# An encoder layer on eight cores: GpSimd's work reordered, a third gather slot, gate products ahead of the last convolution chunk, rows of the next sequence between the last residual tiles

### What does this kernel compute?

```python
h = rms_norm(x, norm1_g);  z = h @ w_in          # 1024 -> 3584 columns
gates = sigmoid(z[..., 1536:] + b_gate)           # 2 x 1024 columns
v = z[..., :512] * sigmoid(z[..., 512:1024])
v = depthwise_conv31(v) + conv_b
y_conv = silu(layer_norm(v)) @ w_conv_out
y_pool = pooled(u=z[..., 1024:1536], windows=(2, 4, 8, 16)) @ w_pool * pool_scale
x = x + (gates[..., :1024] * y_conv + gates[..., 1024:] * y_pool) @ w_out
h = rms_norm(x, norm2_g)
aff = softmax(h @ w_router)                       # 16 experts
val, idx = top_k(aff per expert, 256)             # each expert picks 256 of 2048 rows
ye = (silu(h[idx] @ w_gate) * (h[idx] @ w_up)) @ w_down * val
x = x.at[idx].add(ye)
x = x + sigmoid(rms_norm(x, norm3_g) @ w_pg + b_pg) * rms_norm(p @ w_ple)
out = rms_norm(x, final_g)
```

### What was edited?

GpSimd: in each sequence the DMAs issued behind the fourth chunk's reload (`Wout` or `PTS`, and three or more `convert` calls) move behind the roots of the LayerNorm. The gather buffers become three, so the gather of expert ex + 2 is issued where that of ex + 1 was. The bf16 weights of the `CONV` experts are loaded by ScalarE's queue one expert ahead, not by SP's. TensorE: two pairs of gate products are placed ahead of the convolutions of chunk 3, two more among the transposes; the pairs of the first block then run ahead of the branch products, in two sets of PSUM banks, under a semaphore of their own (`gp`). The boundary between the sequences: six row tiles of the next sequence instead of four are loaded at tile 12, in buffers that no longer overlap the residual tiles, and squared and normalised one per residual tile. The search: the candidate is made from a lower value computed while TensorE sums.

```diff
-    XT = [at(k, "xtA%d" % i, [128, D], F32) for i, k in enumerate((166, 142, 146, 182, 150, 154, 158, 162))]
+    XT = [at(k, "xtA%d" % i, [128, D], F32) for i, k in enumerate((166, 142, 146, 182, 186, 170, 150, 154))]
...
-    xg = [em.take("xg%d" % sl, [128, 4, HW], F32) for sl in range(2)]
+    xg = [em.take("xg%d" % sl, [128, 4, HW], F32) for sl in range(3)]
...
                 if s == 0 and n == 12:
                     e.wait_ge(sem["mg"], 32)
-                    for m in range(16, 20):
+                    for m in range(16, 22):
                         load_a(m)
...
-                if s == 0 and n >= 12:
+                if s == 0 and 12 <= n < 14:
                     e.wait_ge(sem["x1s%d" % (n % 4)], 16 * (n // 4 + 1))
-                    load_a(20 + n - 12)
+                    load_a(22 + n - 12)
...
         for ex in range(NE):
             if ex in CONV:
-                for c12 in range(NST):
-                    load_w(ex + 1, c12)
-                if ex == CONV[0]:
-                    e.wait_ge(sem["wcv"], 32 * 3 * len(CONV))
-                for m in range(3):
-                    e.wait_ge(sem["eu" if m < 2 else "dn"], 8 * (ex - 1))
-                    e.dma_start(out=WE[ex % 2][m][:], in_=W16[m][nconv(ex), :, :].rearrange("(k p) f -> p k f", p=128)).then_inc(sem["wb%d" % m], 16)
                 continue
-            for c12 in range(NST if ex - 1 in CONV else 0, 12):
+            for c12 in range(12):
                 load_w(ex, c12)
...
# GpSimd, second sequence (the first alike, with Wout and three conversions)
             else:
-                for i in range(4):
+                for i in range(3):
                     e.wait_ge(sem["v2"], 16 * (4 + i + 1))
                     convert(7 + i)
...
-                e.dma_start(out=PTS, in_=p_in, max_dma_last_dim=2048).then_inc(sem["ptc"], 16)
-                for pos in range(11, 13):
-                    convert(pos)
             pool_block(s, 3, 0)
...
                 e.tensor_tensor(out=lrs[:, ln], in0=lrs[:, ln], in1=mhalf[:, 0:8], op=ALU.pow).then_inc(sem["lnr"], 1)
+            e.wait_ge(sem["v2"], 16 * (4 * s + 4))
+            if s == 0:
+                e.dma_start(out=Wout[:].rearrange("p k c -> p (k c)"), in_=w_out).then_inc(sem["wol"], 16)
+                for pos in range(3):
+                    convert(pos)
+            else:
+                e.dma_start(out=PTS, in_=p_in, max_dma_last_dim=2048).then_inc(sem["ptc"], 16)
+                for pos in range(10, 13):
+                    convert(pos)
...
         def gather(ex):
-            sl = ex % 2
-            if ex >= 2:
-                e.wait_ge(sem["trg"], 4 * (ex - 1))
+            sl = ex % 3
+            if ex >= 3:
+                e.wait_ge(sem["trg"], 4 * (ex - 2))
...
         for ex in range(NE):
-            if ex >= 1 and ex + 1 < NE:
-                gather(ex + 1)
+            if ex >= 1 and ex + 2 < NE:
+                gather(ex + 2)
...
# TensorE
-            for g in range(4):
-                conv(s, 3, g)
-
             def gate_products(b, j):
...
-                if J % 32 >= 1:
-                    e.wait_ge(sem["gsa"], 2 * J - 1)
-                mm8(2, 12 + j, b).then_inc(sem["gc"], 1)
-                if J % 32 >= 1:
-                    e.wait_ge(sem["gsa"], 2 * J)
-                mm8(3, 20 + j, b).then_inc(sem["gc"], 1)
+                bank = 4 if b == 0 and j % 2 == 1 else 2
+                back = 2 if b == 0 else 1
+                if J % 32 >= back:
+                    e.wait_ge(sem["gsa"], 2 * (J - back) + 1)
+                mm8(bank, 12 + j, b).then_inc(sem["gp"], 1)
+                if J % 32 >= back:
+                    e.wait_ge(sem["gsa"], 2 * (J - back) + 2)
+                mm8(bank + 1, 20 + j, b).then_inc(sem["gp"], 1)
...
             gate_products(0, 0)
+            gate_products(0, 1)
+            for g in range(4):
+                conv(s, 3, g)
             for g in range(4):
...
                     r.then_inc(sem["ltr"], 1)
+                if g % 2 == 1:
+                    gate_products(0, 2 + g // 2)
...
                 for j in range(8):
-                    if b + j > 0:
+                    if b >= 1:
                         gate_products(b, j)
                     branch_products(b, j)
+                    if b == 0 and 1 <= j < 5:
+                        gate_products(0, j + 3)
...
# ScalarE
+        def load_converted(ex):
+            if ex == CONV[0]:
+                e.wait_ge(sem["wcv"], 32 * 3 * len(CONV))
+            for m in range(3):
+                e.wait_ge(sem["eu" if m < 2 else "dn"], 8 * (ex - 1))
+                e.dma_start(out=WE[ex % 2][m][:], in_=W16[m][nconv(ex), :, :].rearrange("(k p) f -> p k f", p=128)).then_inc(sem["wb%d" % m], 16)
...
         for ex in range(NE):
+            if ex + 1 in CONV:
+                load_converted(ex + 1)
...
# VectorE
             for m in range(12, 16):
                 add_x(n0 + m)
-                if s == 0 and m == 14:
-                    tile_a(16)
-                    tile_a(17)
-                if s == 0 and m == 15:
-                    tile_a(18)
-                x1_norm(n0 + m)
+                if s == 0 and m >= 13:
+                    tile_a(m + 3)
                 if s == 0 and m == 15:
                     tile_a(19)
-                    for jp in range(1, 4):
-                        evac_a(4, jp)
+                x1_norm(n0 + m)
...
         for bit in range(1, 24):
-            count(ALU.is_ge)
-            rstep(e.tensor_scalar(out=tmpT[:], in0=total, scalar1=CAP - 0.5, scalar2=0.5 if bit < 23 else 1.0, op0=ALU.is_ge, op1=ALU.subtract))
-            rstep(e.scalar_tensor_tensor(out=candT[:], in0=tmpT[:], scalar=steps[:, bit - 1:bit], in1=candT[:], op0=ALU.mult, op1=ALU.add))
+            begin_count(ALU.is_ge)
+            step_col = steps[:, bit - 1:bit]
+            rstep(e.scalar_tensor_tensor(out=lowT[:], in0=step_col, scalar=-0.5 if bit < 23 else -1.0, in1=candT[:], op0=ALU.mult, op1=ALU.add))
+            end_count()
+            rstep(e.scalar_tensor_tensor(out=tmpT[:], in0=total, scalar=CAP - 0.5, in1=step_col, op0=ALU.is_ge, op1=ALU.mult))
+            rstep(e.tensor_tensor(out=candT[:], in0=tmpT[:], in1=lowT[:], op=ALU.add))
```

More of the change, by code:

```diff
@@ L51 @@
                "xc0", "xc1", "xc2", "xc3", "x1s0", "x1s1", "x1s2", "x1s3", "h2s0", "h2s1"]
-            + ["wl%d" % i for i in range(NST)] + ["wcv", "wb0", "wb1", "wb2"] + ["xg0", "xg1", "sc0", "sc1", "sc2", "sc3", "wf"]
+            + ["wl%d" % i for i in range(NST)] + ["wcv", "wb0", "wb1", "wb2"] + ["xg0", "xg1", "xg2", "sc0", "sc1", "sc2", "sc3", "wf"]
             + ["%s%d" % (n, i) for n in ("fo",) for i in range(NF)] + ["gn", "ptc", "ept", "epw", "pg", "bp", "rtb", "rtq", "rtl", "hx"])
@@ L203, in gate_value @@
     def gate_value(ex, q):
-        return xg[ex % 2][:, q, HD + ex:HD + ex + 1]
+        return xg[ex % 3][:, q, HD + ex:HD + ex + 1]
     rm = Bump(nc, base, xg_at, 206 * K)
@@ L235, in build @@
     sameq = rm.take("sameq", [128, 128], F32)
-    candT, baseT, tmpT, cntT, needT = [rm.take(n, [128, 1], F32) for n in ("candT", "baseT", "tmpT", "cntT", "needT")]
+    candT, baseT, tmpT, cntT, needT, lowT = [rm.take(n, [128, 1], F32) for n in ("candT", "baseT", "tmpT", "cntT", "needT", "lowT")]
     pTall = at(88, "pTall", [128, 32 * 256], BF16)
@@ L524, in pool_program @@
                         load_gates(2 * i + 1)
-                    elif i == 2:
+                    else:
                         e.dma_start(out=Wco[:].rearrange("p k c -> p (k c)"), in_=w_co).then_inc(sem["wrest"], 16)
                         e.dma_start(out=Wpool[:].rearrange("p g c -> p (g c)"), in_=w_pool).then_inc(sem["wrest"], 16)
-                    else:
-                        e.dma_start(out=Wout[:].rearrange("p k c -> p (k c)"), in_=w_out).then_inc(sem["wol"], 16)
-                        for pos in range(3):
-                            convert(pos)
                     if 1 <= i < 3:
@@ L560, in pool_program @@
                     convert(13 + (n - 16) // 2)
-                if s == 0 and n == 13:
+                if s == 0 and n == 12:
                     root_a(16)
                     root_a(17)
+                if s == 0 and n == 13:
+                    root_a(18)
                 if s == 0 and n == 14:
-                    root_a(18)
-                if s == 0 and n == 15:
                     root_a(19)
@@ L588, in pool_program @@
         gather(1)
+        gather(2)
         e.wait_ge(sem["ee"], 32)
@@ L931, in transposes_x @@
         def transposes_x(ex, kp):
-            sl = ex % 2
+            sl = ex % 3
             if kp == 0:
-                e.wait_ge(sem["xg%d" % sl], 16 * 4 * (ex // 2 + 1))
+                e.wait_ge(sem["xg%d" % sl], 16 * 4 * (ex // 3 + 1))
             n = 4 * ex + kp
@@ L1032, in tile_a @@
             if n == 16:
-                e.wait_ge(sem["gc"], 128)
+                e.wait_ge(sem["gc"], 64)
```

(54 more changed lines are left out.)

### What did one profiled run look like?

One profiled execution on the slowest core, in us unless ns is written; L12 is line 12 of the kernel. 1 busy time (PEld: TensorE's weight loads), 2 busy tenths in 40 slices (PEclk: granted clock), 3 DMA queues, 4 the chain that ended last, 5 costly groups with the idle time before them and its releaser, 6 DMA issues.

```text
span 2000.9 us, 26299 instructions; the slowest of 8 cores (1954.0 to 2000.9 us)
## 1 busy us (share of the span) xinstructions
PE 1671.3 (84%) x8730; PEld 789.1 (39%) x8730; DVE 787.8 (39%) x1146; ACT 603.3 (30%) x904; POOL 738.9 (37%) x672
## 2 busy tenths in 40 slices
PE   4965999968665999834589999979799897959997
PEld 2433444434332444421244444434344343423333
DVE  4527344444253444456712222212122121226776
ACT  4103223344013333311632222212122121216665
POOL 4366311023466011025033636536355353412332
PEclk9976799979886999955789999989899898979999
DMA  9667979672989999879028999999999999854553
GB/s 236 103 115 105 129 121 184 140 226 74 113 110 124 128 163 155 203 219 345 9 65 231 259 263 286 293 263 279 260 285 277 272 281 278 214 135 146 187 193 120
DMA packets 204067, 379.61 MB, mean 190 GB/s; under 512 B 30592, under 2 KB 111872, under 8 KB 203392
## 3 DMA queue, kind: packets, MB, share of 16 engines
q1 hardware_dynamic: 108000, 272.41, 43.1%
q0 software_dynamic: 95936, 105.53, 37.7%
HBM read 352.60 MB, written 120.59 MB: 236 GB/s over the span
## 4 chain that ended last, share of the span: by engine, by line
PE 49%; DMA 25%; DVE 7%; POOL 7%; issue 7%; ACT 3%; SPq 1%; POOLq 0%; DVEq 0%; ACTq 0%
PE ps L670 14%; PE ps L1012 6%; PE ps L985 6%; PE ps L963 5%; PE ps L968 5%; DMA we<-w 5%; DMA stage<-w_exp_down 4%; DMA stage<-w_exp_up 4%; PE ps L813 4%; DMA acc_scr<-xtC 3%; PE ps L792 2%; POOL we L415 2%; DMA stage<-w_exp_gate 2%; DMA V<-v_scr 2%; DMA xg<-h_scr,idxT 2%
## 5 line engine op out<-in xcount | busy, mean ns | idle before, releaser
L670 PE MATMUL ps<-hT,WA 128*128 128x512 bf16 x1792 | 439.6, 402 | 36.6 <-ACT upad L1058 18.1
L415 POOL CAST we<-stage 128x2048 bf16<-128x2048 f32 x120 | 235.0, 1968 | 171.7 <-DMA stage<-w_exp_up 91.8
L670 PEld LDWEIGHTS ps<-hT,WA 128*128 128x128 bf16 x1792 | 180.1, 102 | 260.5 <-issue 111.9
L963 PE MATMUL ps<-xgT,we 128*128 128x512 bf16 x1024 | 246.6, 384 | 25.1 <-DMA we<-w 23.0
L968 PE MATMUL ps<-xgT,we 128*128 128x512 bf16 x1024 | 242.2, 379 | 0.0
L1568 DVE TENSOR_TENSOR hidT<-ps,sge 128x512 bf16<-128x512 f32 x128 | 88.5, 692 | 383.9 <-PE ps L968 368.7
L985 PE MATMUL ps<-we,hidT 128*128 128x512 bf16 x1024 | 232.2, 383 | 4.8 <-DVE hidT L1568 4.6
L610 POOL DMA_INDIRECT acc_scr<-ye,idxT x64 | 101.0, 1579 | 266.0 <-DVE ye L1575 245.1
L1187 ACT ACTIVATE sge<-ps 128x512 f32<-128x512 f32 x128 | 76.4, 597 | 388.5 <-PE ps L963 385.6
L963 PEld LDWEIGHTS ps<-xgT,we 128*128 128x128 bf16 x1024 | 100.6, 99 | 150.2 <-issue 33.1
L432 POOL TENSOR_SCALAR st<-st 128x1 f32<-128x1 f32 x64 | 16.6, 260 | 378.8 <-ACT h2t L1068 325.9
(11 more groups left out here) (196 smaller groups left out, 2053.4 us busy)
## 6 DMA issues: line engine op xcount, KB each, us to landing
stage<-w_exp_gate SPq DMA_DIRECT2D x40, 1024.0 KB, 21.6
stage<-w_exp_up SPq DMA_DIRECT2D x40, 1024.0 KB, 15.0
stage<-w_exp_down SPq DMA_DIRECT2D x40, 1024.0 KB, 13.0
we<-w SPq DMA_DIRECT2D x18, 2048.0 KB, 31.4
xtA<-x SPq DMA_DIRECT2D x32, 512.0 KB, 9.6
xtC<-x SPq DMA_DIRECT2D x32, 512.0 KB, 12.1
acc_scr<-xtC SPq DMA_DIRECT2D x32, 512.0 KB, 7.7
x<-acc_scr SPq DMA_DIRECT2D x32, 512.0 KB, 3.4
```

What stands on the lines that cost most here:

```text
L415: e.tensor_copy(out=WE[ex % 2][c // 4][:, 2 * (c % 4):2 * (c % 4) + 2, :], in_=stage[ch % NST][:]).then_inc(sem["wc"], 1)
L670: r = e.matmul(psf(bank), lhsT=WA[:, j, k, :], rhs=hT[:, k, b * 512:(b + 1) * 512], start=(k == 0), stop=(k == 7))
L963: r = e.matmul(psf(2 + f % 2), lhsT=Wg[:, k, f * 128:(f + 1) * 128], rhs=xgT[sl][:, k, :], start=(k == 0), stop=(k == 7))
```

### How fast was the old version?

| what | value |
|---|---|
| time, median of 3 runs | 2020.78 us (2019.8 to 2199.36) |
| the profiled execution's own time | 2002.49 us |
| its span on the slowest core (core 2) | 2000.9 us |
| spans of the eight cores | 1954.0 to 2000.9 us |
| granted clock of core 2, mean | 0.901 |
| TensorE busy | 1671.3 us (84%) |
| VectorE, ScalarE, GpSimd busy | 787.8, 603.3, 738.9 us |
| DMA over the span | 379.61 MB, mean 190 GB/s |
| share of the chain that ended last | PE 49%, DMA 25%, DVE 7%, POOL 7% |

### What happened to the run time?

Run time went up by 6.6%.

The changed kernel took 2155.09 us (median of 4, 2136.88 to 2177.6) against 2020.29 us: a ratio of 1.066, 95% interval 1.054 to 1.078. The forecast was 1989 us. In some executions one die shows a lower granted clock and the time is longer: ratios and intervals leave these out, medians and ranges do not.

A forecast was written before the change was run, and what follows sets the result against it. TensorE bounds the long matmul stretches at full clock, but around the LayerNorms it waits for GpSimd and VectorE. 2020.8 - 8 - 12 - 7 - 8 = 1986 us, with 3 us given back 1989 us, range 1966 to 2009.

The forecast's parts named there:

- the sentence on the slower side: Strongest way to slower: gate products delay convolutions, deferred issues hold back pool blocks, early converted weights crowd out casts' transfers; about 2032 us.
- a gain of 10 us in the second sequence: Second sequence's LayerNorm: GpSimd's DMA issues follow the root, removing some 10 us of VectorE's 13.57 us wait.
- late issues as a way to slower: Part of the slower case of about 2032 us: deferred DMA issues hold back the last pool blocks.
- Gate products ahead of the last convolution, rows of the next sequence: Mixing part: three gate pairs done early take some 10 us from later, less some 3; earlier rows give 6 to 8.
- a gain of 8 us at the first sequence's LayerNorm: First sequence's LayerNorm, where TensorE waits for GpSimd and VectorE: later DMA issues and early gate products gain 8 us.
- 12 us at the second's: Second sequence's LayerNorm: DMA issues behind the root and gate products done early, less the convolution's delay, gain 12 us.
- 7 us at the boundary between the sequences: Start of the next sequence: earlier loads and rows give back 6 to 8 us of idle time, summed as 7 us.
- delayed by 5 to 8 us: Last chunk's convolution: two pairs of gate products standing ahead of it delay its landing by 5 to 8 us.
- The third gather slot: Experts: aims at 23.4 us of waits for gathered rows, much coming back as waits for weights; counted 8 us gain.
- The search: Plainer candidate step counted as nothing, because its two-operand steps still share the time with GpSimd's casts.
- 3 for interference: Whole kernel: 3 us given back for interference among transfers, moving the forecast from 1986 to 1989 us.

### Why was the prediction wrong?

**The main cause: ScalarE was held by the loads it had to issue, and I never priced that.** The change moves the loads of the converted weights, three of 2 MB for each of six experts, from the queue of SP, which issues most DMAs and computes nothing, to ScalarE's. The prediction named these loads only in the sentence on the slower side, as traffic that crowds out other transfers, and gave them no term. In the changed kernel the third load of an expert keeps ScalarE for 24 to 33 us in five of the six experts (slowest core), and TensorE stands still because its PSUM banks are not emptied: 102 us of waits for ScalarE's activation in the mean of the cores. With only these loads given back to SP the kernel took 2059.9 us, 1.026 times the kernel before beside it, where the changed kernel has 1.066, and the expert stretch fell from 1024.8 to 931.2 us. With only these loads moved in the kernel before, it took 2098.2 us where the kernel before took 2001.3 us. With only the third load of each expert issued by SP, 52 of the 94 us went; the other 41 us went only when SP issued the first two as well, and why those cost time without a hold is not settled.

The trace of the kernel before had a sign of it. The loads of its first converted expert stood on SP as

```profile
1067.90 18.79 SPq L368 DMA_DIRECT2D we<-w  x3
```

an issue time of 18.8 us for three instructions, up to 22.9 us for one. On SP no product stands behind such an issue. The question that was missing is what the queue's owner does meanwhile. The Trainium skill, "DMA: Bandwidth & Descriptors", section "Issuing engines are not separate DMA queues", says that issuing from several engines saves only the sequencer's time to initiate a DMA, "which is usually small relative to the DMA itself". The runs agree that a second queue brought no transfer time (40.6 us from issue to landing in the changed kernel, against 32.2 us with all loads by SP), and differ on "small": one issue lasts 26.2 us, for a load that landed 41.9 us after it began.

**The second cause: the deferred DMA issues held GpSimd later, where it costs more.** The prediction counted the move of GpSimd's issues behind the LayerNorm's roots as a gain of 10 us in the second sequence. That step was right: VectorE waits 0.30 us for the root and not 13.57 us, and from the landing of the last convolution input to the normalisation it took 19.2 us, not 29.4 us (mean of the cores):

```profile
624.01 8.51 DVE L1321 TENSOR_SCALAR xh<-R,mv,lrs 128x512 bf16<-128x512 f32 x11 [0.30 <-POOL lrs L537]
```

But the DMAs issued behind the roots are unfinished when the next conversions come, between the residual tiles. One half of a conversion there is held until the DMA issued before it has landed, and that one now has more ahead of it: GpSimd is held 39.5 and 53.4 us, in front of the norms that the router and the stores wait for, where the kernel before had 16.7 and 18.2 us. With these issues put back ahead of the roots the mixing part ended at 844.4 us and not at 898.7 us, 54 us earlier, and the kernel took 2101.5 us, 1.048 times the kernel before and not 1.066. With the loads given to SP in both, the difference is 40 us (883.9 against 844.4 us), and in time 2059.9 against 2011.0 us. The prediction did name late issues as a way to slower, but as a delay of pool blocks; the damage came one stage later.

**Gate products ahead of the last convolution, rows of the next sequence: right in kind, smaller.** The prediction counted a gain of 8 us at the first sequence's LayerNorm, 12 us at the second's (10 us of it from the roots) and 7 us at the boundary between the sequences. With both causes undone the mixing part ended 12 us earlier than before (844.4 against 856.3 us), where 17 us of the forecast's 27 remain without the roots' 10 us. The products and the rows were not run apart, and a second trace with the old mixing part ended it at 852.9 us, so the gain is 8 to 12 us. The convolution was forecast to be delayed by 5 to 8 us. In the second sequence the two pairs take 9.8 us, after a wait of 7.6 us for ScalarE to empty a bank, but in part while the convolution's input is still on its way: from its landing to the last statistics of the LayerNorm it took 13.8 us before, 18.9 us in the changed kernel and 20.0 us with both causes undone (means of the cores), so the delay is 5 to 6 us, as forecast.

```profile
605.54 9.78 PE L666 MATMUL ps<-hT,WA 128*128 128x512 bf16 x32 [7.55 <-ACT upad L1060]
615.16 1.50 PE L700 MATMUL ps<-T,V 128*128 128x128 bf16 x24
```

**The third gather slot: wrong in sign.** The prediction counted 8 us of gain from a third buffer for gathered rows, with most of the removed wait coming back as waits for weights. With both causes undone, TensorE's waits for gathered rows fell from 25.1 to 1.2 us, and those for converted weights rose from 11.6 to 47.6 us; the expert stretch grew by 13 us. All of the wait came back, and more. From the barrier ahead of the experts on, that kernel differs from the kernel before only in the slot with its earlier gathers and in the search, so the slot is the likely cause; but it was not tried alone, and that the earlier gathers delay the weights is read from these waits and not shown.

**The search: right.** Its new candidate step was counted as nothing. From the first to the last of the 32 counts it took 89.0 us before (864.4 to 953.4 us) and 86.6 us after (918.1 to 1004.7 us) on the slowest cores, 85.6 and 86.9 us in the mean of the cores. The new last step waits as the old one did:

```profile
938.44 1.25 DVE L1529 TENSOR_TENSOR candT<-tmpT,lowT 128x1 f32<-128x1 f32 x1
```

It ends at 939.69 us, when GpSimd's cast that began at 937.78 us and lasts 1.89 us has ended; the step with one operand in PSUM takes 0.16 us during the next cast, as in all its 184 instances on the eight cores. By the Trainium skill, "SBUF — State Buffer", section "SBUF: two separate sides", a VectorE operation with two SBUF inputs and a GpSimd operation that reads SBUF exclude each other for a whole instruction; the trace agrees.

**The sum.** Forecast was 35 us of gain less 3 for interference. What the runs give is a loss of 94 us of the expert stretch for ScalarE's loads and 40 to 54 us of the mixing part for the deferred issues (4.0 to 4.8% and 1.8 to 2.2% of the time), and for all the rest together a ratio of 1.0045 (1.0014 to 1.0076) to the kernel before.

### What carries over to other kernels?

Before DMA issues move to an engine that computes, look in the trace at how long they last (not only when they land) on the engine that has them now, and ask what the new engine would leave undone meanwhile; here the third of three large loads in a row held it. Moving DMA issues off one critical place can put them in front of another: look which issue is held, and count what its queue still has on the way when it comes. And where transfers fill a stretch, an earlier request for one stream is paid by another: a wait that is removed has to be looked for in the other waits before it is booked.

### What did the runs show of the hardware that was not expected?

- Of three loads of 2 MB issued one behind the other by ScalarE, the first two took 0.4 and 1.0 us to issue and the third 26.2 us (up to 33.4 us in other experts of that core), but 4.1 us in one expert of the six. The long ones end 3 to 7 us before the first of the three loads has landed. With two per expert none lasted over 1.5 us on any core. SP's own issue took 0.37 us in the middle of such a hold.
- A held half of GpSimd's conversions goes on 0.40 to 0.47 us after the DMA issued just before it has landed, in all 177 holds of over 4 us. With eight DMAs issued in the 60 us before, that made 39.5 and 53.4 us; with some 50 us more between, 10.2 us. Which issue is held did not change with the time between, only with the order.
- The loads took longer to land by ScalarE's queue (40.6 us in the changed kernel) than by SP's (32.2 us), although SP's queue also carries the f32 stages. ScalarE issues the three within 2 us of each other, SP spreads them; which of the two makes the difference was not tried.
